# A two-layer diffusion step with attention and 16 experts: the second gate's gain product ahead of the last branch, the next modulation ahead of the output projection, another order of weight slots, and sample gathers inside the prompt's routing

## The chip, the cores and the metric

The kernel runs on one NeuronCore of a Trainium2 chip, as one program. The metric is the device time of one execution, in microseconds. All data are 32-bit floats. TensorE (PE) multiplies, VectorE (DVE) and ScalarE (ACT) work on its results, GpSimd (POOL) does side work and some transfers, and SyncE (SP) issues nearly all loads.

## What is computed

Two layers over 128 context tokens (the prompt) and 256 latent tokens (the sample), model width 1024. Cut to what matters here:

```python
mod = silu(cond) @ w_ada + b_ada              # per layer, for prompt and sample
shift1, scale1, gate1, shift2, scale2, gate2 = split(mod, 6)
h = rmsnorm(x, norm1) * (1 + scale1) + shift1
z = h @ w_in                                  # three mixers and three gates
merged = sum(sigmoid(g_b) * (o_b @ w_br_b) for b in range(3))
x = x + gate1 * (merged @ w_out)
h = rmsnorm(x, norm2) * (1 + scale2) + shift2
aff = softmax(h @ w_router)                   # 16 experts
gate, idx = top_k(aff.T, 2 * n // 16)         # 16 prompt and 32 sample tokens each
ye = (silu(h[idx] @ w_gate) * (h[idx] @ w_up)) @ w_down * gate
x = x + gate2 * scatter_add(ye, idx)
```

## The kernel before

Every engine's program is written out by hand, with semaphores between them. Each layer has an attention part (445 us in the first layer up to the output projection), a routing part, and an expert part (451 us of loading in layer 0) that streams the experts' weights.

**Weights and slots.** Weights come as units of 128 x 2048 numbers, 1024 KB each. `PLAN` lists the 64 attention units of a layer in the order of use; after them come the experts' 192 units, 12 per expert (4 gate, 4 up, 4 down). A unit goes into one of 18 slots: 0 to 7 are the ring, 8 to 17 (`EXTRA`) lie in regions of the arena that are free only late in the layer. `placed` fixes at build time which unit goes into which slot, and in what order; the queue of SyncE issues the loads strictly in that order. Before each it waits for `used` of the slot (TensorE has read its last tenant), and for an extra slot's first use also for the events in `ready`. After the first round through the slots, neighbouring slots are filled in pairs, two units by one load; then both tenants must be used up. `filled` of a slot tells TensorE that the unit has landed.

**Around the change.** TensorE's order at the end of a layer's attention is: the last products of the gates (`product`, L1986), two small matmuls for the router's shift (L2322), the eight chunks of the last branch (`branch` 2, L2038, slots of `br2`), then in layer 0 the gain of the second gate (`half_ada` with `gain2`, four units in slots 8, 9, 10 and 16, L1919) and the blocks 0 to 3 of the next layer's first modulation (`ada_block`, L1850, a unit each), and then the output projection (`out`, L2353, `wout` in four ring slots) by token tiles 1, 2, 0 (`LATE`), two halves each. Between these stand the turns of the new x (`h2_turn`, transposes, L1795), the router's matmuls (`router`, L1823) and the transposes of affinities and positions. The halves of tile 0's projection are interleaved by chunk. In layer 0 block 4 of the modulation stands between the turn of tile 0 and its router, blocks 5 to 7 behind the first gathers; in layer 1, which has no next layer, gain2 stands there instead, in two parts around `h2_turn(l, 2)`.

**Routing.** VectorE finds for every expert the best tokens: `affinities` (softmax), `positions` (rounds of max and replace, then a running sum), `positions_out` and `dispatch_part` (one-hot matrices DD). TensorE gathers the chosen tokens by matmuls with DD: `gather_sample` (L2409, two matmuls per chunk of width 128) and `gather_prompt` (L2414), both into one bank per chunk, `gather_bank`. Chunks 5 to 7 share banks with other work or with chunks 0 and 1, so they come after these are read. ScalarE (even chunks) and VectorE (odd chunks) evacuate them with scale and shift, `gather_out`. Then the experts begin: `wide` (L2434), four matmuls per unit.

The second gate's row is sent by GpSimd through device memory and comes back broadcast as G2, which VectorE needs for the first expert's output. `rows_out_first` on ScalarE copies the next modulation's row (`ada_mm`) out of its bank.

`placed`, where the extra slots come in:

```python
sooner, later, last_open = [8, 9, 10, 16, 6, 7, 15, 17, 11], at[0:2] + [12, 13], at[2:6] + [14]
turn = sooner + later + last_open if layer + 1 == DEPTH else sooner + last_open + later
for slot in (sooner + later if layer + 1 < DEPTH else turn) + turn:
    of, unit = ahead.pop(0) if ahead else (layer, experts.pop(0))
    put(of, [unit], [slot])
```

`ahead` holds gain2's four units and, in layer 0, the eight blocks of the next modulation; `at` holds the slots of `br2` and `wout`.

## Time and profile before

| | |
|---|---|
| median of 3 runs | 1894.42 us (1891.48 to 1895.23) |
| the profiled execution, its own time | 1894.14 us |
| its span in the profile | 1892.3 us |
| mean granted clock of TensorE | 0.988 |
| TensorE busy (matmuls) | 1756.9 us, 93% of the span |
| VectorE, ScalarE, GpSimd busy | 672.9, 333.0, 320.1 us |
| moved by DMA | 541.15 MB, mean 286 GB/s |
| chain that ended last | PE 78%, DMA 12%, DVE 4%, SPq 3%, ACT 2% |

The span runs from the first to the last record of the profile; the execution's own time has 1.8 us around it. "Busy" counts a pipelined matmul from its start to its modelled end, so 93% doesn't mean that TensorE is at its peak. Each 32-bit matmul leaves two records. "SPq" is SyncE's queue. Positions in time are counted from the span's start.

### The profile page before, as it was taken

Reading aid. Unit: us, or ns where it says so; the run is one execution under the profiler, and the core shown is the slowest. Engines: PE = TensorE matmul, PEld = TensorE weight load, DVE = VectorE, ACT = ScalarE, POOL = GpSimd, SP = SyncE. Lnnn points to the kernel's source line nnn. Section 1 sums busy time; section 2 is a strip of 40 time slices with the busy share of each in tenths; the row PEclk is TensorE's granted clock in tenths of the full one; section 3 lists DMA queues with packets and bytes.
Section 4 is the critical chain, followed back from the end, with each engine's and each line's share of the span. In section 5 each row is a group of like instructions: output and inputs, shape, how many; then the busy total and the mean of one; then the engine's idle time right before and its main releaser. Section 6 shows DMA issues by size and latency. Waiting matters only on the chain.

```text
span 1892.3 us, 21686 instructions
## 1 busy us (share of the span) xinstructions
PE 1756.9 (93%) x8638; PEld 974.6 (52%) x8638; DVE 672.9 (36%) x1385; ACT 333.0 (18%) x818; POOL 320.1 (17%) x349
## 2 busy tenths in 40 slices
PE   7999999999998988889899999999999999897886
PEld 4557877784533323233255587788844333332322
DVE  2235547742412212121123454567433221211212
ACT  3232223220201001000032322232112010100101
POOL 0225564320000000000002446623200000000000
PEclk9999999999899999999999999999999999999999
DMA  9245221249499999999961732322548999999996
GB/s 370 108 168 230 95 109 59 78 184 418 200 421 429 429 429 430 429 429 430 427 233 51 274 141 79 123 82 98 230 190 343 429 429 430 429 429 429 429 429 292
DMA packets 58082, 541.15 MB, mean 286 GB/s; under 512 B 6984, under 2 KB 7288, under 8 KB 14208
## 3 DMA queue, kind: packets, MB, share of 16 engines
q1 hardware_dynamic: 56448, 535.65, 68.4%
q0 software_dynamic: 1536, 4.13, 0.6%
q8 instruction: 70, 1.15, 0.2%
q14 instruction: 28, 0.23, 0.0%
HBM read 536.54 MB, written 3.21 MB: 285 GB/s over the span
## 4 chain that ended last, share of the span: by engine, by line
PE 78%; DMA 12%; DVE 4%; SPq 3%; ACT 2%; issue 1%; DVEq 0%; ACTq 0%
PE banks L2434 25%; PE banks L1986 10%; DMA arena<-in_w_exp 8%; PE banks L1948 7%; PE banks L2038 7%; PE banks L1795 4%; PE banks L2353 4%; PE banks L2010 4%; DMA ring<-in_w_exp 3%; SPq L694 3%; PE banks L2513 3%; PE banks L2211 2%; PE banks L2152 1%; PE banks L2409 1%; DMA ring<-in_w_att 1%; PE banks L1903 1%
## 5 line engine op out<-in xcount | busy, mean ns | idle before, releaser
L2434 PE MATMUL banks<-arena 128*64 128x512 f32 x1680 | 380.6, 597 | 30.8 <-DMA arena<-in_w_exp 19.0
L2434 PE MATMUL banks<-ring,arena 128*64 128x512 f32 x1392 | 313.1, 595 | 22.7 <-DMA ring<-in_w_exp 12.6
L2434 PEld LDWEIGHTS banks<-arena 128*64 128x64 f32 x1680 | 116.9, 137 | 272.8 <-issue 218.3
L2434 PEld LDWEIGHTS banks<-ring,arena 128*64 128x64 f32 x1392 | 97.2, 137 | 221.4 <-issue 178.3
L1731 DVE TENSOR_TENSOR arena<-banks,arena 32x512 f32<-32x512 f32 (+1 forms) x128 | 87.9, 687 | 265.6 <-PE banks L2434 264.3
L1948 PE MATMUL banks<-ring,arena 128*128 128x384 f32 (+1 forms) x416 | 132.9, 478 | 2.1 <-ACT arena L1086 1.3
L1795 PE MATMUL banks<-arena 128*128 128x128 f32 (+3 forms) x734 | 106.0, 279 | 26.6 <-DVE arena L1716 18.6
L1795 PEld LDWEIGHTS banks<-arena 128*128 128x128 f32 (+3 forms) x734 | 82.2, 140 | 88.1 <-DVE arena L1716 36.3
L2038 PE MATMUL banks<-arena,ring 128*128 128x384 f32 x384 | 126.8, 488 | 0.0
L1188 ACT ACTIVATE arena<-banks 128x512 f32<-128x512 f32 x32 | 19.1, 597 | 511.3 <-PE banks L2434 511.3
L1948 PEld LDWEIGHTS banks<-ring,arena 128*128 128x128 f32 x416 | 78.1, 190 | 52.7 <-ACT arena L1086 1.9
L822 POOL COPY arena<-arena 128x32 f32<-128x32 f32 x4 | 0.8, 212 | 597.2 <-ACT arena L1086 596.8
L1986 PE MATMUL banks<-ring 128*128 128x192 f32 x544 | 96.8, 328 | 0.8 <-DVE arena L1394 0.8
L2038 PEld LDWEIGHTS banks<-arena,ring 128*128 128x128 f32 x384 | 72.1, 190 | 48.9 <-issue 1.5
L1716 DVE TENSOR_TENSOR arena<-arena,banks 128x512 f32<-128x512 f32 x32 | 22.0, 688 | 208.7 <-PE banks L2434 208.7
L1986 PEld LDWEIGHTS banks<-ring 128*128 128x128 f32 x544 | 89.0, 190 | 2.9 <-DVE arena L1394 1.3
L2353 PE MATMUL banks<-ring,arena 128*128 128x512 f32 x192 | 84.9, 595 | 1.2 <-DVE arena L1394 1.2
L1713 DVE TENSOR_TENSOR arena<-banks,arena 128x512 f32<-128x512 f32 x32 | 22.1, 692 | 172.2 <-ACT arena L1188 172.2
L924 POOL TENSOR_TENSOR arena<-arena 128x1024 f32<-128x1024 f32 x1 | 2.4, 2368 | 443.6 <-DVE arena L1741 443.6
L998 ACT ACTIVATE arena<-banks,arena 128x384 f32<-128x384 f32 x144 | 71.5, 509 | 18.6 <-DVE arena L1334 18.3
L2513 PE MATMUL banks<-arena 128*128 128x512 f32 (+1 forms) x112 | 54.0, 638 | 21.7 <-DVE arena L1731 18.6
L1332 DVE TENSOR_REDUCE arena<-banks 128x1 f32<-128x384 f32 x144 | 58.4, 460 | 28.3 <-PE banks L2152 16.4
(264 smaller groups left out, 2111.7 us busy)
## 6 DMA issues: line engine op xcount, KB each, us to landing
arena<-in_w_exp SPq DMA_DIRECT2D x69, 2048.0 KB, 31.0
ring<-in_w_exp SPq DMA_DIRECT2D x69, 2048.0 KB, 29.3
ring<-in_w_att SPq DMA_DIRECT2D x80, 1024.0 KB, 7.2
arena<-in_w_exp SPq DMA_DIRECT2D x72, 1024.0 KB, 27.5
ring<-in_w_exp SPq DMA_DIRECT2D x36, 1024.0 KB, 13.3
ring<-in_w_att SPq DMA_DIRECT2D x26, 768.0 KB, 8.3
arena<-in_w_att SPq DMA_DIRECT2D x12, 1024.0 KB, 11.5
ring<-in_w_att SPq DMA_DIRECT2D x8, 672.0 KB, 9.2
```

The costliest lines, as they stand in the source:

```text
L694: sp.dma_start(span(group), a["w_exp"][l, c0:c1].rearrange("(p n) -> p n", p=P))\
L998: ins = nc.scalar.activation(PB[:, b, lo:hi], PS[:, 2 * m + bank, c:c + hi - lo], ACT.Exp, scale=SCALE[kind], bias=NB[:, b, r:r + 1], accu ...
L1332: ins = nc.vector.reduce_max(MX[:, b, r:r + 1], PS[:, 2 * m + bank, c:c + w], AX)
L1731: ins = nc.vector.tensor_tensor(y[32 * e:32 * e + hi - lo, BF * h:BF * h + BF], PS[64 * h + lo:64 * h + hi, 5], G2[64 * h + lo:64 * h + hi ...
L1795: return pe.transpose(out, src, IDT[0:rows, 0:rows])
L1948: ins = pe.matmul(ps[:, 0:width], hT[:, k, P * t:P * t + P], slots[n][:, c0:c0 + width], start=k == 0, stop=k == KC - 1)
L1986: ins = pe.matmul(ps[:, 0:HALF], lhs[:, k], rhs[:, k], start=k == 0, stop=k == 3)
L2010: ins = pe.matmul(ps[:, 0:HALF], lhs[:, k], rhs[k], start=k == 0, stop=k == 3)
L2038: ins = pe.matmul(ps[:, 0:TOK], w[:, k, P * (c % 4):P * (c % 4) + P], o[:, k], start=k == 0, stop=k == 3)
L2353: ins = pe.matmul(ps, MG[:, k, P * t:P * t + P], slots[n][:, c0:c0 + BF], start=k == 0, stop=k == KC - 1)
L2434: ins = pe.matmul(PS[64 * h:64 * h + 64, bank], lhs(k), slots[i][:, c0:c0 + BF], start=k == 0, stop=k == KC - 1)
L2513: ins = pe.matmul(combine_bank(g, n)[:, c:c1], w, YS[0 if t else 1][:, BF * h + c:BF * h + c1], start=True, stop=True)
```

## The change

- gain2's product (all eight half blocks) stands ahead of the last branch in both layers, always in bank 5; VectorE adds its bias and hands the row to GpSimd ahead of the branch's products.
- In layer 0 all eight blocks of the next modulation stand ahead of the output projection; ScalarE copies the row ahead of its routing work.
- `placed`: in layer 0 blocks 5 to 7 go into slots 8, 9 and 10 again (behind gain2) instead of 2, 3 and 12, and the first experts go round the slots in another order; in layer 1 as well. Pairs begin after 18 single loads of experts (before after 19 in layer 0 and 25 in layer 1).
- The projection of tile 0 goes half by half, with the routing's small steps inside; wout's slots are let go in the second half.
- The sample gathers of group 0 have half banks of their own (banks 4 and 5, four chunks each) and are all ahead of the prompt's positions; ScalarE evacuates all eight of them (four before). Prompt gathers share banks by columns.
- VectorE: `h2_out(l, 1)` earlier; positions and dispatch of the sample between the two halves of tile 0's residual; the fill of YS[1] with zeros behind the gather evacuations.

The diff, cut to its core:

```diff
@@ placed
-        sooner, later, last_open = [8, 9, 10, 16, 6, 7, 15, 17, 11], at[0:2] + [12, 13], at[2:6] + [14]
...
+        early = [8, 9, 10, 16, 6, 7, 15, 17, 11]
+        if layer + 1 < DEPTH:
+            turn = [16] + at[0:2] + [12, 13, 6, 7, 15, 17, 11, 8, 9, 10]
+        else:
+            turn = [6, 7, 15, 17, 11, 8, 9, 10, 16] + at[0:2] + [12, 13]
+        turn += at[2:6] + [14]
+        for slot, (of, unit) in zip(early + early[0:3], ahead):
+            put(of, [unit], [slot])
+        for slot in turn:
+            put(layer, [experts.pop(0)], [slot])
@@ banks of the gathers
+        def gather_sample_bank(g, c):
+            return PS[:, 4 + c // 4, P * (c % 4):P * (c % 4) + P] if g == 0 else PS[:, 6 + c % 2, 0:P]
+        def gather_prompt_bank(g, c):
+            w = GE * CAP_P
+            return PS[:, (6, 7, 1, 3, 1, 3, 1, 3)[c], w * c:w * c + w] if g == 0 else PS[:, 6 + c % 2, P:P + w]
@@ scalar
                 act.wait_ge(aa_ok.s, aa_ok.at(l, 1))
+                if l + 1 < DEPTH:
+                    act.wait_ge(gain_out.s, gain_out.at(l, 64))
+                    rows_out_first(l + 1)
...
+                for c in range(KC):
+                    if c % 4 == 0:
+                        act.wait_ge(sample_mm.s, sample_mm.at(l, c // 4 + 1))
+                    sample_out(0, c)
                 gather_out(0)
@@ vector
+                dve.wait_ge(gain_mm.s, gain_mm.at(l, 1))
+                nc.vector.tensor_tensor(ROW0[:, 0:256], PS[:, 5, 0:256], BR[:, BF:BF + 256], ALU.add)\
+                    .then_inc(gain_row.s, 1)
                 for c in range(KC):
                     branch(l, ("br2", c))
...
                 affinities(1)
-                nc.vector.memset(YS[1], 0.0)
                 nc.vector.memset(XG[:, KC * GE * CAP:], 0.0).then_inc(pad_ok.s, 1)
@@ tensor
                 ins.then_inc(shift_mm.s, 1)
+                for k in range(KC):
+                    ins = half_ada(l, "gain2", PS[:, 5], k)
+                ins.then_inc(gain_mm.s, 1)
                 pe.wait_ge(stored_d.s, stored_d.at(l, 32))
                 for c in range(KC):
                     branch(l, 2, c)
...
                 if l + 1 < DEPTH:
-                    gain(0, KC)
                     pe.wait_ge(shift_ok.s, shift_ok.at(l, 2))
-                    next_ada(0, 4)
+                    for k in range(KC):
+                        ins = ada_block(l + 1, 0, k, PS[:, 4])
+                    ins.then_inc(ada_mm.s, 1)
...
                 router(l, 0)
-                pair = [user_bank(l, ("out", 0, h)) for h in range(2)]
...
+                h2_turn(l, 1)
+                for h in range(2):
+                    ps = user_bank(l, ("out", 0, h))
+                    for k in range(KC):
+                        ins = out(ps, 0, h, k)
                         if k == KC - 1:
                             ins.then_inc(user_mm.s, 1)
+                        elif h and k % 2:
+                            ins.then_inc(used[place[l, ("wout", k // 2)][0]].s, 1)
+                        if (h, k) == (0, 1):
+                            router(l, 1)
+                        if (h, k) == (0, 5):
+                            affinity_turn(l, 0)
+                        if (h, k) == (1, 6):
+                            position_turn(l, 0)
...
                 for c in range(2):
                     gather_sample(0, c)
+                h2_turn(l, 2, 4, KC)
+                for c in range(2, 4):
+                    gather_sample(0, c)
+                router(l, 2)
+                for c in range(4, KC):
+                    gather_sample(0, c)
                 affinity_turn(l, 1)
...
-                for c in range(5):
+                for c in range(KC):
                     gather_prompt(0, c)
```

TensorE at the end of layer 0's gates, before (L2322 the shift, L2038 branch 2, L1919 gain2, L1850 the modulation blocks, L2353 the projection, L1795 transposes):

```order
L2322 MATMUL banks<-arena 128x16 x2
L2038 MATMUL banks<-arena,ring 128x384 x32
L1919 MATMUL banks<-arena 32x256 x32
L1850 MATMUL banks<-ring,arena 32x512 x8
L1850 MATMUL banks<-arena 32x512 x8
L2353 MATMUL banks<-ring,arena 128x512 x24
L1795 MATMUL banks<-arena 128x128 x8
```

and after (the same operations are at L2341, L2057, L1938, L1869, L2361, L1813):

```order
L2341 MATMUL banks<-arena 128x16 x2
L1938 MATMUL banks<-arena 32x256 x32
L2057 MATMUL banks<-arena,ring 128x384 x32
L1869 MATMUL banks<-ring,arena 32x512 x8
L1869 MATMUL banks<-arena 32x512 x24
L2361 MATMUL banks<-ring,arena 128x512 x24
L1813 MATMUL banks<-arena 128x128 x8
```

gain2's 32 matmuls now stand ahead of the branch, and 32 matmuls of the modulation in place of 16 ahead of the projection.

SyncE's queue in layer 0 from the first expert unit on, before ("used8" is the wait for slot 8; user_dve and user_mm are waits of `ready`):

```order
L694 DMA arena<-in_w_exp 128x2048 [waits user_dve]
L694 DMA arena<-in_w_exp 128x2048 [waits used8]
L694 DMA arena<-in_w_exp 128x2048 [waits used9]
L694 DMA arena<-in_w_exp 128x2048 [waits used10]
L694 DMA arena<-in_w_exp 128x2048 [waits used16]
L694 DMA ring<-in_w_exp 128x2048 [waits used6]
L694 DMA ring<-in_w_exp 128x2048 [waits used7]
L694 DMA arena<-in_w_exp 128x2048 [waits used15]
L694 DMA arena<-in_w_exp 128x2048 [waits used17]
L694 DMA arena<-in_w_exp 128x2048 [waits used11]
L694 DMA ring<-in_w_exp 128x2048 [waits used5]
L694 DMA ring<-in_w_exp 128x2048 [waits used4]
```

and after, from the first expert unit on:

```order
L709 DMA arena<-in_w_exp 128x2048 [waits used16]
L709 DMA ring<-in_w_exp 128x2048 [waits used2]
L709 DMA ring<-in_w_exp 128x2048 [waits used3]
L709 DMA arena<-in_w_exp 128x2048 [waits user_dve] x2
L709 DMA ring<-in_w_exp 128x2048 [waits used6]
L709 DMA ring<-in_w_exp 128x2048 [waits used7]
L709 DMA arena<-in_w_exp 128x2048 [waits used15]
L709 DMA arena<-in_w_exp 128x2048 [waits used17]
L709 DMA arena<-in_w_exp 128x2048 [waits used11]
L709 DMA arena<-in_w_exp 128x2048 [waits used8]
L709 DMA arena<-in_w_exp 128x2048 [waits used9]
L709 DMA arena<-in_w_exp 128x2048 [waits used10]
```

Before, slot 11 is the tenth of the experts' slots and wout's (5, 4, 1, 0) follow it; now slots 8 to 10 stand between, and slots 2, 3, 12 and 13 are near the front.

TensorE behind layer 0's last projection, before (L1823 router, L2409 sample gathers, L2414 prompt gathers, L1850 modulation blocks):

```order
L1795 MATMUL banks<-arena 128x128 x8
L1850 MATMUL banks<-arena 32x512 x4
L1823 MATMUL banks<-arena 128x16 x8
L2409 MATMUL banks<-arena 128x128 x4
L1795 MATMUL banks<-arena 16x128
L2409 MATMUL banks<-arena 128x128 x6
L1850 MATMUL banks<-ring,arena 32x512 x8
L1850 MATMUL banks<-arena 32x512 x4
L1795 MATMUL banks<-arena 128x16
L2414 MATMUL banks<-arena 128x64 x5
L2409 MATMUL banks<-arena 128x128 x2
L2414 MATMUL banks<-arena 128x64
```

and after (L1842 router, L2406 sample gathers, L2413 prompt gathers):

```order
L1813 MATMUL banks<-arena 128x128 x4
L2406 MATMUL banks<-arena 128x128 x4
L1813 MATMUL banks<-arena 128x128 x4
L2406 MATMUL banks<-arena 128x128 x4
L1842 MATMUL banks<-arena 128x16 x8
L2406 MATMUL banks<-arena 128x128 x8
L1813 MATMUL banks<-arena 16x128
L1813 MATMUL banks<-arena 128x16
L2413 MATMUL banks<-arena 128x64 x8
```

All sixteen matmuls of the sample's gathers now stand ahead of the prompt's, eight of them ahead of the router, and no modulation block is left here.

## Rows read from the trace of the kernel before

**Rows 1.** Stages: stretch, length, busy by engine, granted clock, DMA share, GB/s

```profile
476.70:500.50 23.80, 21.43 (x86) 11.48 (x84) 13.07 (x37) 7.10 (x13) 0.00 (x0) 0.93 0.05 12
500.50:951.60 451.10, 403.73 (x1874) 151.09 (x1873) 94.64 (x173) 36.47 (x74) 0.00 (x0) 0.97 1.01 427
...
1390.40:1410.50 20.10, 20.10 (x72) 10.64 (x70) 5.11 (x11) 5.26 (x10) 0.00 (x0) 1.00 0.05 17
...
1443.00:1875.30 432.30, 385.43 (x1788) 138.97 (x1784) 86.39 (x140) 31.39 (x62) 0.00 (x0) 0.99 1.00 424
```

**Rows 2.** TensorE's waits, layer 0's experts: waited for, us, times, longest

```profile
PE banks L2434 <- DMA arena<-in_w_exp: 10.0, 9, 1.9
...
PE banks L2434 <- DMA ring<-in_w_exp: 5.6, 7, 2.0
```

**Rows 3.** SyncE's DMA issues in order of time, layer 0

```profile
440.09 3.13 SPq L694 DMA_DIRECT2D arena<-in_w_exp  x5
443.27 1.88 SPq L694 DMA_DIRECT2D ring<-in_w_exp  x2
445.20 53.32 SPq L694 DMA_DIRECT2D arena<-in_w_exp  x3
```

**Rows 4.** TensorE in order of time, layer 0 (start, us, what)

```profile
417.53 20.91 PE L2038 MATMUL banks<-arena,ring 128*128 128x384 f32 x64
438.37 3.66 PE L1919 MATMUL banks<-arena 128*32 128x256 f32 x64
441.85 1.90 PE L1850 MATMUL banks<-ring,arena 128*32 128x512 f32 x16
```

**Rows 5.** Line 698 in 417.8 to 419.9: gain2's loads, layer 0

```profile
L698 SPq DMA_DIRECT2D arena<-in_w_att x4: 328/328/332, 417.9 to 419.9; - x4
...
DMA to landing us min/median/max: 6.9/9.6/12.3
```

**Rows 6.** The same in 1352.5 to 1354.6, layer 1

```profile
L698 SPq DMA_DIRECT2D arena<-in_w_att x4: 328/328/512, 1352.6 to 1354.3; - x4
...
DMA to landing us min/median/max: 6.8/9.7/12.5
```

**Rows 7.** Windows (columns as in rows 1) around drops of the clock

```profile
493.40:496.70 3.30, 1.69 (x15) 1.09 (x18) 3.05 (x6) 0.67 (x1) 0.00 (x0) 1.00 0.00 0
497.10:507.30 10.20, 10.20 (x53) 8.34 (x49) 5.64 (x22) 3.85 (x8) 0.00 (x0) 0.50 0.77 311
...
1436.00:1442.60 6.60, 6.50 (x28) 5.73 (x30) 3.11 (x10) 3.02 (x8) 2.01 (x4) 0.50 0.70 281
```

**Rows 8.** Windows from the projection's start to the first expert, layers 0 and 1

```profile
445.40:513.60 68.20, 65.24 (x260) 36.57 (x256) 26.92 (x75) 16.38 (x32) 2.01 (x4) 0.92 0.65 264
...
1374.40:1441.50 67.10, 62.93 (x288) 36.29 (x290) 27.68 (x77) 16.36 (x31) 4.01 (x8) 0.96 0.58 232
```

**Rows 9.** TensorE, start of the projection, layer 1; [idle before <-releaser]

```profile
1374.39 20.87 PE L2353 MATMUL banks<-ring,arena 128*128 128x512 f32 x48 [1.24 <-DVE arena L1394]
```

**Rows 10.** TensorE in order of time, layer 1's routing tail

```profile
1422.72 2.37 PE L1919 MATMUL banks<-arena 128*32 128x256 f32 x40
...
1426.04 1.50 PE L1919 MATMUL banks<-arena 128*32 128x256 f32 x24
...
1435.30 0.20 PE L1795 MATMUL banks<-arena 16*128 16x16 f32 x1 [2.21 <-DVE arena L1649]
...
1438.71 1.17 PE L2409 MATMUL banks<-arena 128*128 128x128 f32 x4
```

**Rows 11.** VectorE in order of time, layer 1

```profile
1431.14 0.91 DVE L1674 MEMSET arena<- 128x1024 f32 x1 [0.16 <-issue]
```

**Rows 12.** The chain that ended last: twelve expert units, layer 0

```profile
530.89 20.84 PE banks L2434 x96
```

**Rows 13.** Line 694 in 498.1 to 498.4: the tenth expert load

```profile
DMA to landing us min/median/max: 4.8/4.8/4.8
```

**Rows 14.** SyncE's first issue after layer 1's first expert unit

```profile
1443.97 2.04 SPq L694 DMA_DIRECT2D ring<-in_w_exp  x2
```

More of the change, by code:

```diff
@@ L305, in placed @@
         experts = [("expert", n) for n in range(ALL_EXP)]
-        sooner, later, last_open = [8, 9, 10, 16, 6, 7, 15, 17, 11], at[0:2] + [12, 13], at[2:6] + [14]
-        turn = sooner + later + last_open if layer + 1 == DEPTH else sooner + last_open + later
-        for slot in (sooner + later if layer + 1 < DEPTH else turn) + turn:
-            of, unit = ahead.pop(0) if ahead else (layer, experts.pop(0))
+        early = [8, 9, 10, 16, 6, 7, 15, 17, 11]
[5 more added lines that the diff above has]
+        for slot, (of, unit) in zip(early + early[0:3], ahead):
             put(of, [unit], [slot])
+        for slot in turn:
+            put(layer, [experts.pop(0)], [slot])
         pairs = [sorted(at[n:n + 2]) for n in range(0, RING, 2)] + [[6, 7], [9, 10], [13, 8], [15, 14], [16, 17]]
@@ L1611, in residual @@
                         .then_inc(ms_t.s, 1)
+                    if i == 1:
+                        h2_out(l, 1)
                     dve.wait_ge(root_t.s, root_t.at(l, i + 1))
@@ L1804, in norm_turn, with h2_turn @@
                 ins.then_inc(ht_mm.s, 1)
-            def h2_turn(l, n):
+            def h2_turn(l, n, first=0, last=KC):
                 pe.wait_ge(x1_half.s, x1_half.at(l, n + 1))
-                for c in range(KC):
+                for c in range(first, last):
                     if c == 4:
@@ L1813, in h2_turn @@
                                       X[:, LATE[n], P * c:P * c + P]))
-                ins.then_inc(h2_mm.s, 1)
+                if last == KC:
+                    ins.then_inc(h2_mm.s, 1)
             def router(l, n):
@@ L2327, in _ @@
                     branch(l, 2, c)
-                def next_ada(first, last):
-                    if l + 1 < DEPTH:
-                        for k in range(first, last):
-                            ins = ada_block(l + 1, 0, k, PS[:, 4])
-                        if last == KC:
-                            ins.then_inc(ada_mm.s, 1)
-                def gain(first, last):
-                    for k in range(first, last):
-                        ins = half_ada(l, "gain2", PS[:, 5 if l + 1 < DEPTH else 4], k)
-                    if last == KC:
-                        ins.then_inc(gain_mm.s, 1)
                 if l + 1 < DEPTH:
-                    gain(0, KC)
                     pe.wait_ge(shift_ok.s, shift_ok.at(l, 2))
-                    next_ada(0, 4)
+                    for k in range(KC):
+                        ins = ada_block(l + 1, 0, k, PS[:, 4])
+                    ins.then_inc(ada_mm.s, 1)
                 pe.wait_ge(user_dve.s, user_dve.at(l, evacuated(USER_AT["br2", KC - 1])))
@@ L2365, in _ @@
                 router(l, 0)
-                pair = [user_bank(l, ("out", 0, h)) for h in range(2)]
-                for k in range(KC):
-                    for h in range(2):
-                        ins = out(pair[h], 0, h, k)
+                h2_turn(l, 1)
[3 more added lines that the diff above has]
+                        ins = out(ps, 0, h, k)
                         if k == KC - 1:
                             ins.then_inc(user_mm.s, 1)
-                    if k % 2 and k < KC - 1:
-                        ins.then_inc(used[place[l, ("wout", k // 2)][0]].s, 1)
-                    if k == 1:
-                        h2_turn(l, 1)
-                    if k == 2:
-                        router(l, 1)
-                    if k == 3:
-                        affinity_turn(l, 0)
-                owed.append(place[l, ("wout", 3)][0])
-                position_turn(l, 0)
-                if l + 1 == DEPTH:
-                    gain(0, 5)
-                h2_turn(l, 2)
-                if l + 1 < DEPTH:
-                    next_ada(4, 5)
-                else:
-                    gain(5, KC)
-                router(l, 2)
+                        elif h and k % 2:
[6 more added lines that the diff above has]
+                            position_turn(l, 0)
+                owed.append(place[l, ("wout", 3)][0])
+                h2_turn(l, 2, 0, 4)
                 def gather_sample(g, c):
@@ L2445, in _ @@
                     gather_sample(0, c)
-                affinity_turn(l, 1)
-                for c in range(2, 5):
-                    gather_sample(0, c)
-                next_ada(5, KC)
-                if l + 1 == DEPTH:
-                    pe.wait_ge(gain_row.s, gain_row.at(l, 1))
-                    gather_sample(0, 5)
+                h2_turn(l, 2, 4, KC)
[4 more added lines that the diff above has]
+                    gather_sample(0, c)
+                affinity_turn(l, 1)
                 position_turn(l, 1)
@@ L2455, in _ @@
                 pe.wait_ge(xn_t.s, xn_t.at(l, 3))
-                for c in range(5):
-                    gather_prompt(0, c)
-                if l + 1 < DEPTH:
-                    pe.wait_ge(mod_row.s, mod_row.at(l + 1, 1))
-                    gather_sample(0, 5)
-                gather_prompt(0, 5)
-                for c in range(6, KC):
-                    gather_sample(0, c)
+                for c in range(KC):
                     gather_prompt(0, c)
```

66 lines of the change are left out of this document (29 added, 37 removed).

## The prediction

> **What bounds the kernel now.** I read the stages first [rows 1]: in each layer's expert stage (500.5 to 951.6 us, and 1443.0 to 1875.3 us) the DMA engines are busy all the time, at 427 and 424 GB/s, and the fetching ends some 11 to 17 us before the stage or the program does. TensorE is busy too (404 of 451 us), but it waits for expert weights: 15.6 us in layer 0, in 16 small waits [rows 2]. So an expert stage ends when its last weight has landed, and two things set that: when the unbroken fetching starts, and how many of the 192 units are already there. A unit is 1024 KB. Before the stage the queue stands idle for 23.8 us in layer 0 (12 GB/s) and 20.1 us in layer 1 (17 GB/s) [rows 1]. The queue's own timeline says why [rows 3]: 5, 2 and 2 expert loads leave at 440.1 to 445.7 us, nine in all, and the tenth leaves only at 498.2: it goes into slot 11, whose tenant (block 4 of the next modulation) is used up late in the routing, and everything behind it, wout's slots too, waits in order.
>
> **Part 1, gain2 ahead of the last branch: a new wait.** Branch 2 starts at 417.5 us, in the same breath as the last gate product ends; it takes 20.9 us, then come 64 records of gain2 in 3.66 us [rows 4]. In the changed order gain2 is first. Its four loads don't move in the queue: they stand behind wout 3, which waits for slot 0, and that is let go only when the last gate product is through. So they leave at 417.9 to 419.9 us and land 6.9 to 12.3 us after their issue, about 2.45 us apart [rows 5]: at 424.8 the first, at 432.2 the last. TensorE has to stand still for them; the last unit's quarter (0.9 us) ends at 433.1. **Branch 2 begins 15.6 us late.** In layer 1 the loads leave at 1352.6 to 1354.3 and land 6.8 to 12.5 us after [rows 6]: 1366.8, plus 0.9, against a branch that began at 1352.3: 15.4 us late. Nothing on TensorE covers this: behind gain2, in order, stand the branch, the projection and the routing.
>
> The stall's second price is the clock. After a thin stretch of TensorE (1.69 busy of 3.3 us) the trace grants 0.50, the 1.2 GHz level, for the next 10.2 us, and in layer 1 for 6.6 us around the first experts [rows 7]. In the stall it works 0.9 us in every 2.45. I take 5 us of branch 2 at half clock, 2.5 us of loss per layer; the bounds are 0 and 5 (all of a 10 us dip busy, as at 497.1). The Trainium skill ("TensorE: Matmul & The Clock Gate", "Why this matters for your kernels") speaks against such a gap: an idle stretch sends the clock back to half, and it returns only under work. By that rule the 2.5 us are due, without it the forecast is 5 us lower over both layers; no row before shows a gap at this place.
>
> What a unit costs in the stall is taken from its landings, 2.45 us. The skill's "DMA: Bandwidth & Descriptors" ("Where 436 GB/s comes from") says that memory binds such loads at about 358 GB/s per core, beside a 425 GB/s measurement of its own; a unit would then take 2.93 us and the two stalls together would be some 4 us longer. The trace disagrees, 427 GB/s over 451 us [rows 1], and I go by it.
>
> **Part 2, all eight modulation blocks ahead of the projection.** Eight blocks take 1.90 us a pair [rows 4], 7.6 us; four stood there already, four come from the routing. Their loads are in time: blocks 5 to 7 now use slots 8 to 10, free as gain2 eats them. So in layer 0 the projection starts at 417.5 + 15.6 + 20.9 + 2.5 + 7.6 = 464.1 (now 445.4 [rows 8]). In layer 1 there are no blocks, but 1.24 us in which the projection waits for VectorE's last branch product [rows 9]: 1352.3 + 15.4 + 20.9 + 2.5 + 1.2 = 1392.3 (now 1374.4).
>
> **Part 3, the routing tail.** From the projection's start to the first expert matmul is 67.1 us in layer 1 [rows 8]. Out of it go gain2 (2.37 + 1.50 us), the sample gathers 6 and 7, which stand behind the prompt's for want of a bank (2 x 0.96 us of the 1.17 us shown, half clock) and now lie ahead [rows 10], and the 0.91 us fill of YS on VectorE, which stands ahead of the second positions [rows 11]. The position chain of the samples moves under the second half of the last projection, where about 1 us is to spare, so nothing there. In: the last router waits for its two copies of H2, about 1.2 us, which gain2 covered. 67.1 - 3.9 - 1.9 - 0.9 + 1.2 = 61.6 us, and I use that in both layers. The first expert matmul then comes at 525.7 (now 513.6) and 1453.9 (now 1441.5): **TensorE's stage starts 12.1 and 12.4 us late.** The gather evacuations of the samples on ScalarE (eight instead of four) run while the prompt's positions are found, and the copy of the modulation row moves ahead of the routing; both I cost at nothing. If that cover is gone, the experts wait for the last evacuations as they now wait for those behind gathers 6 and 7, so at most the 1.9 us taken off above.
>
> **Part 4, the slots.** Slot 11 no longer blocks, so 13 experts instead of nine go out before wout's slots (four units, 9.8 us of fetching gained in advance). But there are 18 slots. wout's four and slot 14 come free from some 42 us after the projection's start (506 in layer 0), five more units land by about 521, and then **every slot is full and the queue stands idle until TensorE eats**. The next load in layer 0 is a pair for slots 2 and 3, experts 1 and 2: three units at 1.74 us (20.84 / 12 [rows 12]), so it leaves at 525.7 + 5.2 = 530.9, and its first bytes flow 2.3 us later (4.8 us from issue to landing of a single unit [rows 13] less 2.45). From 533.2 there are 174 units left. Before, 183 took 451.1 us, 2.465 each: 174 take 428.9, so the last lands at 962.1; the first pairs wait some tenths more for their second slot: 962.3, **10.7 us later**. In layer 1 the 19th unit leaves now at 1443.97 [rows 14], with 18 there; from 1446.3 the 174 need 429.0 us. After, a pair (experts 0 and 1) leaves at 1453.9 + 3.5, flows from 1459.7 and the last unit lands at 1888.7, **13.4 us later**. What follows a last landing is unchanged, and so is layer 1 up to its gates.
>
> **Sum:** 1894.1 us (the profiled execution) + 10.7 + 13.4 = 1918 us. The median of the three runs stands 0.3 us above the profiled one, so no correction.
>
> **The rivals.**
> 1. *The tail shrinks more and the clock stays up.* No loss in branch 2 and a tail of 57 us: 7 us per layer less, 1904 us. For it: the last four sample gathers now fill the wait for affinities. Against: TensorE already waits 2.21 us for the prompt's positions [rows 10] with gathers ahead of them, and a faster start only bares more of that chain.
> 2. *The clock stays down.* Five us in branch 2, a tail of 63.2 (only gain2 goes) and half clock in the first expert units: 9 us more in all, 1927 us. For it: the bare waits of rival 1 are just the thin stretches after which [rows 7] shows 0.50.
> 3. *Faster: gain2's weights are there in time*, and the wait in part 1 doesn't exist. The experts would then start at 507.6 and 1436.0; the slots are full at about 502, fetching resumes at 515.1 and 1441.8 and ends at 944.2 and 1870.8, 7.4 and 4.5 us sooner: 1882 us, by the four extra units. It decides from the point where the first expert matmul comes ahead of about 515.0 in layer 0 and 1440.5 in layer 1. For it: the slots 8, 9, 10 and 16 themselves are free early. Against: the queue is in order, wout 3 stands ahead of them, and [rows 5, 6] show the landings.
> 4. *No change*, within 3.8 us: the delay and the four units would have to cancel, a start of the experts within about 2 us of those points.
>
> **How the numbers follow.** Forecast 0.76; rival 1 0.08; rival 2 0.08; rival 3 0.05; rival 4 0.03. TensorE as the bound wouldn't help: its start moves by 24.5 us too. The range of 1905 to 1928 takes in rivals 1 and 2 nearly whole and the forecast with both clock bounds. A measurement of this kernel tells 0.2% (3.8 us) from no change: faster 0.05, same 0.03, slower 0.92.
>
> **What would show it.** In the profile after: TensorE's timeline with gain2 in four lumps over some 15 us and a DMA on the ring or arena as its releaser, granted clock under 1.00 around the start of branch 2; branch 2 from about 433 and 1368; no load waiting 46 us for the modulation block, but two idle stretches of the queue in place of one, the second ending with the first expert units; the expert stage at 426 GB/s throughout; first expert matmul near 526, and 12 us after its old place in layer 1 (less the shift of layer 0). Wrong would be: gain2 in one lump at 418 (rival 3), or the last landing of layer 0 before 952.

## The result, and the profile after

The changed kernel takes **1922.5 us** (median of 4 runs, 1921.9 to 1924.5) against 1894.8 us for the kernel before on the same chip (4 runs, 1891.5 to 1895.5): ratio 1.0149, 95% interval 1.0137 to 1.0161. It is slower. The forecast was 1918 us, with a range of 1905 to 1928. The profiled execution took 1921.9 us (span 1920.1, mean granted clock 0.983), so 27.7 us more than the profiled one before, where 24.1 were forecast.

| | before | after |
|---|---|---|
| TensorE busy (matmuls) | 1756.9 us | 1763.4 us |
| mean DMA rate | 286 GB/s | 282 GB/s |
| projection starts, layers 0 and 1 | 445.4, 1374.4 | 463.0, 1402.5 |
| first expert matmul | 513.6, 1441.4 | 525.2, 1464.7 |
| first expert matmul of layer 1 to the end of the span | 450.9 us | 455.4 us |

Where the time goes first is on TensorE's timeline of layer 0, which answers to [rows 4] (start, us, what, and in brackets the idle time ahead of it with its releaser):

```profile
416.77 0.61 PE L2341 MATMUL banks<-arena 2*128 2x16 f32 x4 [0.52 <-DVE arena L1593]
425.23 1.94 PE L1938 MATMUL banks<-arena 128*32 128x256 f32 x16 [7.85 <-DMA arena<-in_w_att]
427.66 1.94 PE L1938 MATMUL banks<-arena 128*32 128x256 f32 x16 [0.49 <-DMA arena<-in_w_att]
430.10 1.07 PE L1938 MATMUL banks<-arena 128*32 128x256 f32 x16 [0.50 <-DMA arena<-in_w_att]
432.54 1.55 PE L1938 MATMUL banks<-arena 128*32 128x256 f32 x16 [1.37 <-DMA arena<-in_w_att]
434.02 22.07 PE L2057 MATMUL banks<-arena,ring 128*128 128x384 f32 x64
456.02 1.92 PE L1869 MATMUL banks<-ring,arena 128*32 128x512 f32 x16
457.76 5.33 PE L1869 MATMUL banks<-arena 128*32 128x512 f32 x48
463.02 20.87 PE L2361 MATMUL banks<-ring,arena 128*128 128x512 f32 x48
```

gain2 was one piece of 3.66 us. Now it is four lumps, each released by a DMA, and the branch starts at 434.0 instead of 417.5. Layer 1 shows the same (shifted by the 12.4 us that layer 0 hands on):

```profile
1371.91 1.93 PE L1938 MATMUL banks<-arena 128*32 128x256 f32 x16 [7.15 <-DMA arena<-in_w_att]
...
1402.45 20.87 PE L2361 MATMUL banks<-ring,arena 128*128 128x512 f32 x48 [1.24 <-DVE arena L1418]
```

SyncE's queue says why, as in [rows 3]. It stands on a ring slot until 417.69 (the last of the first four issues is wout 3), and gain2's four loads leave right behind it; their time from issue to landing answers to [rows 5]:

```profile
388.61 28.91 SPq L713 DMA_DIRECT2D ring<-in_w_att  x4
417.69 2.27 SPq L713 DMA_DIRECT2D arena<-in_w_att  x4
...
504.87 6.01 SPq L709 DMA_DIRECT2D ring<-in_w_exp  x4
510.99 0.38 SPq L709 DMA_DIRECT2D arena<-in_w_exp  x1
532.29 0.33 SPq L709 DMA_DIRECT2D ring<-in_w_exp  x1
534.20 0.33 SPq L709 DMA_DIRECT2D arena<-in_w_exp  x1
540.30 0.33 SPq L709 DMA_DIRECT2D ring<-in_w_exp  x1
```

```profile
DMA to landing us min/median/max: 7.5/10.2/12.9
```

The same timeline shows the second part of the story: five loads at 504.9 to 511.4, then nothing until 532.3. The stage windows (columns as in rows 1) put numbers to it, layer 0 and layer 1:

```profile
504.90:520.70 15.80, 12.31 (x71) 8.48 (x69) 11.24 (x35) 7.67 (x17) 0.00 (x0) 1.00 0.82 332
520.70:535.50 14.80, 13.73 (x57) 6.86 (x59) 3.91 (x13) 2.06 (x6) 0.00 (x0) 0.77 0.15 42
535.50:556.00 20.50, 19.44 (x93) 6.67 (x91) 4.06 (x7) 1.06 (x2) 0.00 (x0) 1.00 0.99 389
556.00:964.20 408.20, 361.08 (x1665) 130.50 (x1661) 81.78 (x133) 29.70 (x59) 0.00 (x0) 0.99 1.01 429
```

```profile
1460.40:1472.40 12.00, 11.41 (x47) 5.96 (x49) 2.98 (x8) 1.40 (x4) 0.00 (x0) 0.72 0.15 38
1472.40:1493.90 21.50, 20.44 (x99) 7.04 (x97) 4.58 (x7) 1.66 (x3) 0.00 (x0) 1.00 0.90 365
1493.90:1903.00 409.10, 362.54 (x1665) 131.65 (x1661) 81.78 (x133) 29.69 (x59) 0.00 (x0) 0.98 1.00 427
```

All 18 slots are full while TensorE does the last of the routing (42 and 38 GB/s): 13 expert loads left ahead of these five. When TensorE starts eating, the queue doesn't come up to its full rate at once: 389 and 365 GB/s for some 20 us, where the pairs begin, and 429 and 427 from there. TensorE's waits for expert weights in layer 0 are 17.4 us, against 15.6 in [rows 2]:

```profile
PE banks L2433 <- DMA arena<-in_w_exp: 9.0, 12, 1.9
PE banks L2433 <- DMA ring<-in_w_exp: 8.4, 8, 1.4
```

The routing tail ends with a bare wait for the prompt's positions, now 3.30 us; it was 2.21 in [rows 10]:

```profile
520.82 0.20 PE L1813 MATMUL banks<-arena 16*128 16x16 f32 x1 [3.30 <-DVE arena L1670]
...
525.15 3.61 PE L2433 MATMUL banks<-arena 128*64 128x512 f32 x8
```

### The profile page after: what moved, and what is told of

Read it like the earlier page. It is cut to its first block, busy times and chain, and to the rows that moved or that the text cites. A ratio compares the mean times of both kernels' runs of the same rounds, so it can differ in the third digit from the quotient of the medians.

```text
span 1920.1 us, 21689 instructions
## 1 busy us (share of the span) xinstructions
PE 1763.4 (92%) x8638; PEld 975.3 (51%) x8638; DVE 668.3 (35%) x1377; ACT 335.0 (17%) x826; POOL 320.3 (17%) x349
## 4 chain that ended last, share of the span: by engine, by line
PE 77%; DMA 13%; DVE 3%; SPq 3%; ACT 2%; issue 1%; DVEq 0%; ACTq 0%
PE banks L2433 25%; PE banks L2005 10%; DMA ring<-in_w_exp 8%; PE banks L1967 7%; PE banks L2057 7%; PE banks L2361 4%; PE banks L1813 4%; PE banks L2029 4%; DMA arena<-in_w_exp 3%; PE banks L2505 3%; SPq L709 3%; PE banks L1922 1%; PE banks L2230 1%; PE banks L2171 1%; DMA ring<-in_w_att 1%; DMA arena<-in_w_att 1%
## 5 line engine op out<-in xcount | busy, mean ns | idle before, releaser
L2433 PE MATMUL banks<-arena 128*64 128x512 f32 x1728 | 389.9, 597 | 29.8 <-DMA arena<-in_w_exp 18.0
L2433 PE MATMUL banks<-ring,arena 128*64 128x512 f32 x1344 | 305.3, 597 | 26.2 <-DMA ring<-in_w_exp 16.1
L1813 PE MATMUL banks<-arena 128*128 128x128 f32 (+3 forms) x734 | 106.1, 279 | 28.6 <-DVE arena L1734 18.5
L2057 PE MATMUL banks<-arena,ring 128*128 128x384 f32 x384 | 127.9, 491 | 0.0
L1813 PEld LDWEIGHTS banks<-arena 128*128 128x128 f32 (+3 forms) x734 | 82.9, 141 | 88.4 <-issue 42.2
L1212 ACT ACTIVATE arena<-banks 128x512 f32<-128x512 f32 x32 | 19.1, 597 | 515.0 <-PE banks L2433 515.0
L2057 PEld LDWEIGHTS banks<-arena,ring 128*128 128x128 f32 x384 | 72.9, 192 | 50.4 <-issue 3.7
L2361 PE MATMUL banks<-ring,arena 128*128 128x512 f32 x192 | 85.0, 595 | 1.2 <-DVE arena L1418 1.2
```

Source lines behind the costliest of these rows:

```text
L1813: return pe.transpose(out, src, IDT[0:rows, 0:rows])
L2057: ins = pe.matmul(ps[:, 0:TOK], w[:, k, P * (c % 4):P * (c % 4) + P], o[:, k], start=k == 0, stop=k == 3)
L2361: ins = pe.matmul(ps, MG[:, k, P * t:P * t + P], slots[n][:, c0:c0 + BF], start=k == 0, stop=k == KC - 1)
L2433: ins = pe.matmul(PS[64 * h:64 * h + 64, bank], lhs(k), slots[i][:, c0:c0 + BF], start=k == 0, stop=k == KC - 1)
```

## The experiments

Two causes were to be told apart from rivals: the wait for gain2's weights (theory 1), and a term that I had put at "some tenths", the pairs' wait for their second slot (theory 2). Each kernel was measured beside the kernel before on the same chip. A ratio is to that kernel, with its 95% interval. The chips differ between groups of rows (the changed kernel; e1 to e4; e5 to e8; e9 to e11), and the kernel before took 1894.8, 1894.6, 1895.5 and 1894.6 us beside them, so a difference of medians between groups is good to about 1 us.

| kernel | us, median | ratio | first expert, layers 0 and 1 |
|---|---|---|---|
| changed | 1922.5 | 1.0149 [1.0137, 1.0161] | 525.2, 1464.7 |
| e1_gain_behind | 1903.7 | 1.0048 [1.0033, 1.0063] | 517.9, 1446.9 |
| e2_gain_alone | 1924.2 | 1.0155 [1.0140, 1.0170] | 527.5, 1472.2 |
| e3_loads_first | 1897.6 | 1.0016 [1.0007, 1.0025] | 511.4, 1439.2 |
| e11_one_sooner | 1908.8 | 1.0075 [1.0061, 1.0089] | 516.9, 1450.1 |
| e4_singles | 1913.4 | 1.0103 [1.0086, 1.0120] | 524.3, 1459.9 |
| e5_both | 1888.1 | 0.9962 [0.9950, 0.9973] | 512.8, 1435.0 |
| e9_three_laps | 1888.0 | 0.9966 [0.9954, 0.9978] | 509.9, 1434.5 |
| e10_both_behind | 1888.5 | 0.9971 [0.9958, 0.9985] | 512.4, 1434.2 |
| e6_gain_fed | 1897.9 | 1.0017 [1.0009, 1.0026] | 515.0, 1445.9 |
| e7_before_singles | 1895.3 | 1.0004 [0.9995, 1.0013] | 515.0, 1442.7 |
| e8_fed_singles | 1898.4 | 1.0016 [1.0006, 1.0027] | 514.3, 1445.1 |

### The wait by itself: the change without it, and it without the change

```diff
@@ e1_gain_behind, to the changed kernel (DVE's add moves with it)
-                for k in range(KC):
-                    ins = half_ada(l, "gain2", PS[:, 5], k)
-                ins.then_inc(gain_mm.s, 1)
...
+                for k in range(KC):
+                    ins = half_ada(l, "gain2", PS[:, 5], k)
+                ins.then_inc(gain_mm.s, 1)
```

The pieces move from ahead of the last branch to behind it.

> The changed kernel with one part undone: in both layers gain2's four matmuls and its add stand behind the last branch's matmuls again; the modulation blocks, the slots and the sample gathers stay as the change has them. Theory 1 (all of the loss comes from TensorE standing at gain2 for weights that stand behind the third block of the output projection in the load queue, about 8 us and 7 us): the branch starts at once, and the time is about 1897 us (1894 to 1900), no wait for a DMA of some us ahead of the branch. Rival A (the moved parts of the routing and the new slot order cost the time, the stall is covered by idle time behind it): 1915 us or more. Rival B (half the loss comes from the first expert pairs, which now wait for their second slot): about 1908 us.

Measured: 1903.7 us. 18.8 us of the loss go with the place of gain2's matmuls, which fells rival A, but 9 us stay, more than theory 1 alone allows (its range ended at 1900). TensorE's timeline shows some of it in a wait that I hadn't seen coming: the branch starts at once, but the modulation blocks behind gain2 now wait for their loads, 3.6 us in three waits.

```profile
417.96 20.91 PE L2057 MATMUL banks<-arena,ring 128*128 128x384 f32 x64
...
448.33 1.06 PE L1869 MATMUL banks<-arena 128*32 128x512 f32 x8 [1.38 <-DMA arena<-in_w_att]
450.80 1.65 PE L1869 MATMUL banks<-arena 128*32 128x512 f32 x8 [1.41 <-DMA arena<-in_w_att]
```

The rest follows from a later run: e10_both_behind is this kernel with gain2's loads earlier and one more lap of single loads, and it is 15.2 us faster. The lap is worth some 9 of them (e4_singles), so about 6 us are left for these waits and what hangs on them; that is an estimate from the difference.

The other way round, that part alone in the kernel before (the same lines moved, with the add on VectorE ahead of the branch's products):

> The kernel before with that one part alone: gain2's matmuls and add ahead of the last branch in both layers, everything else as before. Theory 1: TensorE stands some 15 us in each layer for gain2's last loads (12.3 us and 12.5 us they took from issue to landing), less what it gains behind, so about 1918 us (1913 to 1924). Rival A (the other parts cost it): within 5 us of the kernel before, about 1895 us.

Measured: 1924.2 us, +29.6 us (0.2 us past the range's end). That one part costs as much as the whole change, with the old slots, the old routing and the old modulation blocks; rival A falls. The rest of the change also costs and gains, some 9 and 10 us by the runs below, and the two nearly cancel. The stall has its size in the changed kernel too:

```profile
424.90 1.93 PE L1912 MATMUL banks<-arena 128*32 128x256 f32 x16 [7.79 <-DMA arena<-in_w_att]
...
433.94 21.82 PE L2031 MATMUL banks<-arena,ring 128*128 128x384 f32 x64
```

### The wait is a matter of the queue: two doses

Nothing moves on TensorE here. In `placed`, gain2's four loads are taken out of the order and put back ahead of a block of the output projection's weights: ahead of `("wout", 2)`, the third, in e3_loads_first; ahead of `("wout", 3)`, the fourth, in e11_one_sooner. (In the changed kernel all four stand behind the fourth block, not behind the third, and they are four, not two as the expectation of e3_loads_first says.)

```diff
+        sooner = [entry for entry in order if entry[0] == layer and entry[1] and entry[1][0][0] == "gain2"]
+        order = [entry for entry in order if not any(entry is one for one in sooner)]
+        first = next(n for n, entry in enumerate(order) if entry[:2] == (layer, [("wout", 2)]))
+        order = order[:first] + sooner + order[first:]
```

> The changed kernel with the two loads of gain2's weights issued ahead of the output projection's third block instead of behind it; no matmul moves. Theory 1: the weights are there when the norm's last matmul ends, the stall of 7.9 us and 7.2 us on a DMA at gain2 goes, and the time is about 1890 us (1886 to 1898). Rival C (the loss comes from TensorE's half clock and the later branch, whatever gain2 waits for): unchanged, about 1922 us. Rival B (pairs in the first lap of the slots cost the greater part): about 1908 us.

Measured: 1897.6 us, 24.9 us less than the changed kernel. The loads leave at 398.39, and gain2 is one lump again:

```profile
398.39 3.67 SPq L717 DMA_DIRECT2D arena<-in_w_att  x4
```

```profile
417.71 3.66 PE L1942 MATMUL banks<-arena 128*32 128x256 f32 x64
421.30 20.91 PE L2061 MATMUL banks<-arena,ring 128*128 128x384 f32 x64
...
449.14 20.87 PE L2365 MATMUL banks<-ring,arena 128*128 128x512 f32 x48
```

Rival C falls: once the weights are there, gain2 ahead of the branch costs nothing near this, and the half clock at this place goes with the wait. Rival B falls as the greater part; what stays, 3 us over the kernel before, is the next question but one. The half dose:

> The changed kernel with gain2's loads issued ahead of the output projection's fourth block only, that is behind its third, where e3_loads_first has them ahead of both: half a dose. In the trace of the changed kernel the queue waits until 407.9 us for the third block's slot and until 417.7 us for the fourth's, and a load issued last of four lands some 14 us later. So the four should land at about 415, 417, 420 and 422 us against a need at 417.4 us: a stall of some 2 us in place of 10, and 1900 us (1897 to 1904). Rival (any wait on TensorE there starts the half clock and costs its full 12 us): 1910 us or more.

Measured: 1908.8 us, above my range and under the rival's 1910. I had the landings 1 to 2 us early, and had counted a stall of 2 us once, where each layer pays:

```profile
418.16 1.07 PE L1942 MATMUL banks<-arena 128*32 128x256 f32 x16
419.45 1.07 PE L1942 MATMUL banks<-arena 128*32 128x256 f32 x16 [0.22 <-DMA arena<-in_w_att]
421.89 1.07 PE L1942 MATMUL banks<-arena 128*32 128x256 f32 x16 [1.37 <-DMA arena<-in_w_att]
424.32 1.94 PE L1942 MATMUL banks<-arena 128*32 128x256 f32 x16 [1.37 <-DMA arena<-in_w_att]
426.19 21.61 PE L2061 MATMUL banks<-arena,ring 128*128 128x384 f32 x64
```

The waits are 3.0 us, the branch begins 4.9 us later than in e3_loads_first (0.5 of it stood there before gain2) and takes 0.7 more, so 5.6 us in layer 0; the first expert is 5.5 us later there and 10.9 in layer 1, and the medians are 11.2 us apart. **A delay of TensorE at this place is paid in full, once per layer**: that is the reading that the forecast rested on. The full stall is the second point: against e3_loads_first the changed kernel has its first experts 13.8 and 25.6 us later, and its median is 24.9 us up.

### The pairs

In `placed`, `for slot in turn:` becomes `for slot in turn + turn:`; so 36 expert units come as single loads before pairs begin, 18 in the changed kernel. In the kernel before they are 19 in layer 0 and 32 in layer 1, by its `placed`: two rounds of 18 slots less gain2's four units. (The 25 given under "The change" is wrong.) So in layer 1 the kernel before refills 14 slots one by one after the restart, and the changed kernel none.

> The changed kernel with a second lap of single loads before the loads of expert pairs begin, so that each of the first experts' slots is refilled as soon as it is free, not when its neighbour is free too. Theory 2 (the pairs' wait for a second slot starts the second lap late and costs 3 to 7 us per layer, my term 'some tenths' was too small): about 1911 us (1906 to 1917), and the stalls on DMA in the first experts of the second lap go. Rival D (those waits cost tenths, the queue makes them up): 1920 to 1922 us.

Measured: 1913.4 us, 9.1 us less. Gain2's stall is there as it was (the four lumps again, the first after 7.46 us), but the queue comes up to its rate sooner. Windows of e4_singles behind the restart, layers 0 and 1:

```profile
530.00:556.00 26.00, 24.59 (x119) 8.46 (x117) 5.00 (x11) 1.67 (x3) 0.00 (x0) 1.00 1.01 413
...
1470.00:1493.00 23.00, 21.94 (x105) 7.49 (x103) 4.59 (x7) 1.65 (x4) 0.00 (x0) 1.00 0.99 408
```

413 and 408 GB/s, for 389 and 365. The restart itself is earlier too. The changed kernel's first load after the restart is a pair for the slots of the second and third expert unit in layer 0, and of the first two in layer 1; e4_singles needs the first unit's slot alone. Layer 1 of the changed kernel, then layers 0 (the second of its two loads, at 527.98) and 1 of e4_singles:

```profile
1469.69 0.33 SPq L709 DMA_DIRECT2D ring<-in_w_exp  x1
```

```profile
509.96 18.35 SPq L709 DMA_DIRECT2D arena<-in_w_exp  x2
...
1463.66 2.68 SPq L709 DMA_DIRECT2D ring<-in_w_exp  x2
```

Behind the layer's first expert matmul that is 3.7 us in both layers, for 7.1 and 5.0 in the changed kernel: 4.7 us of the gain. From layer 1's first expert matmul to the end of the span is 451.7 us (455.4 in the changed kernel; with the pairs as they are it is 456.5, 456.8 and 456.7 in e1, e3 and e11). In layer 0 the next attention starts 4.8 us sooner, of which 0.9 were there at the first expert. So some 4 to 5 us of the loss in each layer are the pairs', and rival D falls. How much of this is the wait for the second slot, and how much that a pair lands as one (7.7 us from issue to landing for the pair of 532.29, 4.8 for the single of 527.98), was not tried apart. The control on the other kernel:

> The kernel before with one more lap of single loads before its pairs. Theory 2 says that pairs cost time in the changed kernel because it has 18 single expert loads ahead of them in each slot's order and its pairs are in an order in which the second slot comes free late; before showed no stall on a DMA in the second lap. If the pairs' cost is the changed order's alone: 1894 to 1896 us, no change. Rival (pairs this early cost any order the same, so the kernel before pays the 9 us too): about 1886 us.

Measured: 1895.3 us, ratio 1.0004: nothing. With the slot order of before, a later start of the pairs gains nothing; an earlier one was not tried. The run doesn't show that the changed order is to blame. In layer 0 of the kernel before, the fetching restarts on wout's slots while the routing still runs, and in layer 1 its first 14 loads after the restart are single already. Either can be why a further lap does nothing.

### Both repairs, and what the rest of the change is worth

> The changed kernel with both repairs: gain2's loads issued ahead of the output projection's third block, and a second lap of single loads before the pairs. If the stall (24.9 us by e3_loads_first) and the pairs' wait (9.1 us by e4_singles) are separate causes, their gains add: 1922.5 - 24.9 - 9.1 = 1888.5 us (1886 to 1891), 0.3% below the kernel before. Rival: with the stall gone the first lap comes sooner against the same loads and the pairs' wait is partly the same time: 1892 to 1895 us.

Measured: 1888.1 us, 0.38% under the kernel before (interval 0.27% to 0.50%). The two gains add to within half a microsecond by the medians, and to within 1.4 us by the ratios, which is about the interval. A third lap of singles and gain2's place:

> e5_both with a third lap of single loads. The pairs' wait is a matter of the first laps, in which no slot has slack: one more lap should find it gone already, so 1888 us within 2 us. Rival (pairs cost something in every lap, each lap made single gives back several us): 1884 us or less.

> e5_both with gain2's matmuls and add behind the last branch again; the loads stay ahead of the output projection's third block. It tells what gain2's place ahead of the branch is worth once its weights are there. If its place is worth nothing on TensorE (the same 3.66 us on either side): 1888 us within 2 us. Rival (behind the branch the row and the modulation come later and the path pays for it): 1891 us or more.

Measured: 1888.0 and 1888.5 us. Neither does anything: one more lap is enough, and with its loads early gain2 may stand on either side of the branch. (Behind it, the last modulation block of layer 0 waits 2.6 us for its load, which the total doesn't show.) What gain2's place ahead of the branch wins is nothing that these runs can tell.

What, then, wins the 7 us? Two kernels take gain2's new place and early loads into the kernel before, without and with the extra lap:

> The kernel before with gain2 ahead of the last branch and its loads ahead of the output projection's third block; routing, slots and modulation blocks stay as before. Theory 1 (the stall is the whole price of the move, the matmuls themselves cost the same on either side of the branch): 1894.6 us, within 2 us of the kernel before (against 1924.2 us for e2_gain_alone, where those loads stand last). Rival (moving the loads ahead makes the third block of the output projection or the branch late instead): 1900 us or more, with a wait for a DMA on TensorE behind gain2.

> e6_gain_fed with the extra lap of single loads: it differs from e5_both in the rest of the change alone (modulation blocks ahead of the projection, the slots' order, the sample gathers within the prompt's routing). The first expert came 6.1 us (layer 0) earlier behind the projection's start with those parts, so e5_both should be faster than this one by the part of that which the fetching does not give back: theory, 4 to 8 us, so this one about 1894 us. Rival (what the routing saves is given back in waits for expert weights, since the fetching sets the time): within 2 us of e5_both.

Measured: 1897.9 and 1898.4 us. e6_gain_fed is 0.17% slower than the kernel before (interval 0.09% to 0.26%); the theory's "within 2 us" was missed by a little, and the rival's wait for a DMA isn't there either. e8_fed_singles is above its forecast of 1894 too: I had put the rest of the change at 4 to 8 us, and it is worth more. Layer 1's timeline, e7_before_singles (gain2 in the routing tail) and then e6_gain_fed; both have their first expert of layer 0 at 515.0:

```profile
1353.57 20.91 PE L2038 MATMUL banks<-arena,ring 128*128 128x384 f32 x64
1375.72 4.56 PE L2353 MATMUL banks<-ring,arena 128*128 128x512 f32 x10 [1.24 <-DVE arena L1394]
```

```profile
1353.67 3.66 PE L1916 MATMUL banks<-arena 128*32 128x256 f32 x64
1357.26 20.91 PE L2035 MATMUL banks<-arena,ring 128*128 128x384 f32 x64
1379.40 1.12 PE L2345 MATMUL banks<-ring,arena 128*128 128x512 f32 x2 [1.24 <-DVE arena L1398]
```

The projection starts 3.7 us later, and from there to the first expert it is 66.5 us for 67.0: taking gain2 out of the tail gives back only some 0.6 of its 3.7 us, since it stood there as filler under waits. In e6_gain_fed TensorE waits bare in its place: 0.94 and 0.67 us for VectorE ahead of the last turns, 1.00 us for ScalarE ahead of the router.

e5_both is 10.3 us under e8_fed_singles (spans: 8.7), so the rest of the change wins, and in three places: the first expert of layer 0 comes 1.5 us sooner; layer 0's expert stage is some 3.6 us shorter, as the starts of the next attention show (e8_fed_singles, then e5_both, 5.1 us apart):

```profile
962.43 4.79 PE L1945 MATMUL banks<-ring,arena 128*128 128x336 f32 x16 [0.75 <-ACT arena L952]
```

```profile
957.37 4.79 PE L1971 MATMUL banks<-ring,arena 128*128 128x336 f32 x16 [0.75 <-ACT arena L967]
```

and layer 1's tail is 61.5 us for 66.4. From these 10.0 us the last expert stage takes back 1.4 (452.1 us to the end for 450.7). My reading is that the first two come from the modulation blocks ahead of the projection, with which four more expert loads go out before wout's slots, and from the routing, and the third from the routing alone; no run takes these parts one by one.

## Why the prediction was right, and where it was off

- **Part 1, the wait, held.** Forecast: branch 2 is 15.6 and 15.4 us late. Measured: 434.02 for 417.53, 16.5 us, and 1380.30 less the 12.4 us of layer 0, 1367.9 for 1352.3, 15.6 us. The loads landed 7.5 to 12.9 us after issue, 6.9 to 12.3 in [rows 5]. e2 and e3 put 29.6 and 24.9 us on this one cause.
- **The clock term was too large, and stood in one place of two.** I took 2.5 us per layer in branch 2. It took 22.07 us in layer 0, 1.2 more than its 20.91, and 20.91 in layer 1. The half clock fell mostly on the lumps themselves: 16 records of gain2 take 1.94 us there and 1.07 at full clock, which cost nothing as long as the next load wasn't there. What the sum had at nothing is the half clock on the first expert units, behind the bare wait for the prompt's positions: 3.61 us for a unit that takes 1.88 at full clock in layer 0, 4.88 for the first two in layer 1, 3.60 at full clock. The Trainium skill's rule ("TensorE: Matmul & The Clock Gate", "Why this matters for your kernels"), that an idle stretch sends the clock back, holds here: 0.50 granted behind the idle 7.85 us.
- **Part 2 held**: projection at 463.0 (464.1), and 1402.45 less 12.4, 1390.0 (1392.3); the difference is mostly the clock term.
- **Part 3's sum held, its terms didn't.** Tail 62.1 and 62.3 us for 61.6. But e6_gain_fed says that gain2's leaving is worth 0.6 us, not 3.9, and e5_both against e8_fed_singles that the rest is worth 4.9 us in layer 1, where my terms for it gave 1.9 + 0.9 - 1.2 = 1.6. Two errors of some 3 us cancelled, and that is luck. Busy time taken from a tail that waits is no gain; which of the moved gathers and halves hides so much was not tried.
- **Part 4 held in kind and was too small.** The last expert load landed at 964.2, 12.6 us later than before (forecast 10.7), and in layer 1 another 15.1 us (13.4). Two terms were mis-sized. The first is the restart. The sum has three expert units at 1.74 us before the first pair leaves in layer 0 and two in layer 1, 5.2 and 3.5 us. It left 7.1 and 5.0 us behind the first expert matmul, by the half clock. The second is "the first pairs wait some tenths more for their second slot". From that first issue to the last landing the sum has 431.4 and 431.3 us, and it was 431.9 and 433.4. Layer 1 shows why: the 429.0 us for 174 units came from the kernel before, which refills its first 14 slots there one by one. Counted the same way, from 2.3 us after the first issue, e4_singles with its single loads needs 428.6 us, and the changed kernel with pairs 431.1. The 9.1 us of e4_singles aren't all that term: about 5 of them, the wait for the first pair instead of the first unit, stood in the sum already.
- **Why the total came so near.** The sum was 3.4 us short on the restarts and 2.6 on the pairs, and 2.2 us long on TensorE's starts (525.2 for 525.7, 1452.3 for 1453.9), which is 3.8 where 3.6 us were missing. The number is partly luck: the clock term, 3.8 us too large in the branch, covers what the restarts lacked.
- **The rivals.** Rival 1 (1904 us) fails on both of its conditions: the clock fell, and the tail was 62 us, not 57. Rival 2 (1927 us) had too much in branch 2 and in the tail, but its half clock in the first expert units is what came. Rival 3, faster with the weights there in time, named the right switch: e3_loads_first throws it and gains 24.9 us. Its 1882 us are wrong by their own sum: the 15.6 and 15.4 us taken out hold gain2's own 3.66 us, which stay. With them the experts start at 511.2 and 1439.6 (e3_loads_first: 511.4 and 1439.2) and the time is 1889.6 us. Against that e3_loads_first is 8 us slower: its first pairs leave 7.7 and 6.3 us behind the first expert, not 5.2 and 3.5, and the rest is about the size of the pairs' further waits. For the same reasons its turning points, 515.0 and 1440.5, were too late: e3_loads_first is ahead of both and is 3 us slower than the kernel before.

## What to carry to other kernels

An instruction moved ahead has to bring its load along: read in the in-order DMA queue what its loads stand behind, and when that is let go, before its place on the engine is discussed. Where slots are all full, look at the first lap after a restart apart from the steady rate: a grouped load waits for the last of its slots, and here this showed in the first lap after the restart alone (a third lap of single loads gained nothing). And busy time that lies under waits is filler; what its removal gives is measured by the time of the path, not by its own length. A stage's length taken from the old kernel carries that kernel's grouping of loads with it.

## What the runs showed of the hardware

- Some 427 to 430 GB/s is the steady rate of this core in the middle of every expert stage of the study. The Trainium skill's 358 GB/s per core ("DMA: Bandwidth & Descriptors", "Where 436 GB/s comes from") is exceeded, so the measurement decides; the 425 GB/s that the same section calls near the fabric's rate is close.
- The half clock after a thin stretch is not a fixed price. With nearly the same stall ahead (7.85, 7.79 and 7.46 us), the same 64 matmuls took 22.07, 21.82 and 20.91 us. The last is e4_singles, which differs only in loads that come later.
- The window of 520.7 to 535.5 us had a granted clock of 0.77: the second drop came as in [rows 7], behind the bare wait for the prompt's positions, and lay in the changed kernel on the prompt's gathers and the first expert unit (its first eight records took 3.61 us, at full clock 1.88).
- The time from issue to landing was nearly the same for gain2's four loads in the changed kernel (7.5 to 12.9 us) and for the same four leaving 19 us sooner in e3_loads_first:

```profile
DMA to landing us min/median/max: 7.5/9.6/11.4
```
